# A two-layer decoder trunk in fp32: seven block products instead of eight in part of each down projection

**Profiler page.** How to read it: one execution, slowest core, us unless ns; L and a number is a source line. 1 busy time by engine, 2 the same in 40 slices (tenths; PEclk the granted TensorE clock), 3 DMA queues, 4 the chain that set the end, 5 groups by cost and what they waited for, 6 DMA issues and landing times.

```text
span 2196.3 us, 36637 instructions
## 1 busy us (share of the span) xinstructions
PE 2181.2 (99%) x13844; PEld 1944.0 (89%) x13844; DVE 1456.1 (66%) x2185; ACT 1127.0 (51%) x1881; POOL 110.4 (5%) x104
## 2 busy tenths in 40 slices
PE   9999999999999999999999999999999999999999
PEld 8999888775888899998899998887868889999987
DVE  8888636788666598874388885345266656888732
ACT  6555524476554565563365554245345546555531
POOL 0000000675000000000000000000000000000000
PEclk9999999999999999999999999999999999999999
DMA  4332332221452233332323323322214422333322
GB/s 164 105 105 95 115 106 63 77 77 49 144 165 79 74 115 105 105 105 96 115 87 105 105 95 115 115 81 87 96 36 138 155 79 77 103 105 105 110 99 78
DMA packets 61953, 221.44 MB, mean 101 GB/s; under 512 B 7953, under 2 KB 8081, under 8 KB 61858
## 3 DMA queue, kind: packets, MB, share of 16 engines
q1 hardware_dynamic: 57456, 208.69, 28.9%
q10 hardware_dynamic: 4402, 11.46, 1.5%
HBM read 218.03 MB, written 2.10 MB: 100 GB/s over the span
## 4 chain that ended last, share of the span: by engine, by line
PE 93%; DVE 4%; ACT 1%; POOL 1%; issue 1%; DMA 0%; DVEq 0%; POOLq 0%
PE ps L2099 12%; PE ps L2100 12%; PE ps L2101 12%; PE ps L2195 11%; PE ps L2197 11%; PE ps L2196 11%; PE ps L479 6%; PE ps L480 6%; PE ps L481 6%; PE ps L2035 1%; DVE e_sc L1768 1%; DVE e_max L1767 1%; DVE e_sc L1783 1%; PE ps L2583 0%; PE ps L2560 0%
## 5 line engine op out<-in xcount | busy, mean ns | idle before, releaser
L417 DVE TENSOR_TENSOR w_lo<-w_raw,w_hi 128x1024 fp32r<-128x1024 f32 x204 | 252.5, 1241 | 358.2 <-ACT w_hi L412 357.3
L412 ACT ACTIVATE w_hi<-w_raw 128x1024 fp32r<-128x1024 f32 x210 | 221.6, 1057 | 311.4 <-PE ps L2197 225.4
L2099 PE MATMUL ps<-t_hi,w_hi 128*128 128x256 f32 x1280 | 362.3, 283 | 0.0
L2100 PE MATMUL ps<-t_lo,w_hi 128*128 128x256 f32 x1280 | 362.2, 283 | 0.0
L2101 PE MATMUL ps<-t_hi,w_lo 128*128 128x256 f32 x1280 | 362.2, 283 | 0.0
L2099 PE MATMUL ps<-x_hi,w_hi 128*128 128x256 f32 x960 | 271.7, 283 | 0.0
L2100 PE MATMUL ps<-x_lo,w_hi 128*128 128x256 f32 x960 | 271.7, 283 | 0.0
L2101 PE MATMUL ps<-x_hi,w_lo 128*128 128x256 f32 x960 | 271.7, 283 | 0.0
L1490 DVE TENSOR_TENSOR w_lo<-f,w_hi 128x1024 fp32r<-128x1024 f32 x152 | 186.2, 1225 | 124.0 <-ACT w_hi L840 124.0
L479 PE MATMUL ps<-x_hi,w_hi 128*128 128x256 f32 (+1 forms) x736 | 250.8, 341 | 1.6 <-DVE x_lo L1367 0.9
L480 PE MATMUL ps<-x_lo,w_hi 128*128 128x256 f32 (+1 forms) x736 | 246.0, 334 | 0.0
(11 more groups left out here) (352 smaller groups left out, 4317.8 us busy)
## 6 DMA issues: line engine op xcount, KB each, us to landing
w_raw<-in_wstream SPq DMA_DIRECT2D x310, 512.0 KB, 3.3
w_raw_odd<-in_wstream SPq DMA_DIRECT2D x80, 512.0 KB, 3.3
tmp<-in_post_gains ACTq DMA_DIRECT2D x8, 512.0 KB, 5.1
gain_bc<-in_gains ACTq DMA_DIRECT2D x7, 512.0 KB, 3.8
h<-in_x SPq DMA_DIRECT2D x4, 512.0 KB, 5.7
c_mem<-in_mem ACTq DMA_DIRECT2D x2, 1024.0 KB, 5.8
out_dram<-h SPq DMA_DIRECT2D x3, 512.0 KB, 2.7
c_gain<-in_mem_gains ACTq DMA_DIRECT2D x2, 512.0 KB, 7.5
```

Of the source, the lines that this page charges most:

```text
L412: nc.scalar.activation(weights(v)[0], raw(v), ACT.Copy).then_inc(w_hi_ready, 1)
L417: nc.vector.tensor_tensor(wl, raw(v), wh.bitcast(f32), ALU.subtract).then_inc(w_ready, 1)
L2099: nc.tensor.matmul(dst, wh[:, at], xh[:, b, :], start=first, stop=False, skip_group_check=True)
L2100: nc.tensor.matmul(dst, wh[:, at], xl[:, b, :], start=False, stop=False, skip_group_check=True)
```

**Starting point.**

| | before |
|---|---|
| median of 3 runs | 2197.93 us (2197.74 to 2197.95) |
| span of the profiled execution | 2196.3 us |
| TensorE busy | 2181.2 us, 99% of the span |
| VectorE busy | 1456.1 us, 66% |
| ScalarE busy | 1127.0 us, 51% |
| GpSimd busy | 110.4 us, 5% |
| chain that ended last: TensorE / VectorE | 93% / 4% |
| DMA over the span | 101 GB/s on average |
| mean granted TensorE clock | 0.999 |

**Computes.**

```python
def swiglu(x, w_gu, w_down):
    g, u = jnp.split(x @ w_gu, 2, axis=-1)
    return (jax.nn.silu(g) * u) @ w_down          # (512 x 2816) @ (2816 x 1024)

# in reference(), twice per layer
f = swiglu(rmsnorm(h, g[N_FFN1_PRE]), ffn_w_gu[layer, 0], ffn_w_down[layer, 0])
h = h + 0.5 * rmsnorm(f, g[N_FFN1_POST])
```

**Change tried.** The first 12 of the 22 inner blocks of each down stage are multiplied as 2 x 2 blocks (two halves of the tokens, two halves of the 12 inner blocks, two halves of the output columns) with seven block products; the other ten inner blocks stay plain. A stage now has 31 weight units: 21 of the block products, which feed two token tiles with 12 matmuls, and 10 plain ones with 24. Sums and differences of weights are formed by 12 instructions on GpSimd, of activations by four larger ones on VectorE; the upper and lower parts of the activations are formed unit by unit beside those of the weights. Intermediate products are copied from PSUM to `f` by ScalarE and added by VectorE. Some weight blocks are loaded more than once. The three held-back units are gone; the last product ends the tiles in another order, and in the part that follows, VectorE and ScalarE split the first four weight units and finish sums of the down stage between the steps of the norm.

The core of the diff, with the new order of work per engine (first the tables, then the loads, GpSimd, ScalarE, VectorE and TensorE):

```diff
-    "ffn": [("gate_up", 2 * FT), ("down", FT)],
+    "ffn": [("gate_up", 2 * FT), ("down", 7 * DQ + 2 * (FT // 2 - 2 * DQ))],
...
-            act_hi = part_sb("act_hi", [P, FT, SEQ], f32r)
+            d_a = part_sb("d_a", [P, 9, 4, SEQ // 2], f32r)
+            w_raw_odd = part_sb("w_raw_odd", [P, 2, UW])
...
+        DOWN_LOADS = (5, 4, 5, 5, 4, 4, 4, 1, 1, 1)
+        X4, X5, X6, KEPT = 4, 5, 6, 7
+        FROM_RAW = {0: (0, 1), 1: (1, 1), 2: (2, 1), 3: (3, 1), 4: (X4, 1), 5: (X5, 1), 8: (1, 2), 11: (X4, 2),
+                    14: (0, 3), 15: (1, 3), 16: (2, 3), 20: (X4, 3), 21: (2, 4), 22: (X6, 3), 23: (3, 4), 24: (1, 4),
+                    25: (X5, 4), 26: (0, 5), 27: (X4, 4), 28: (X6, 4), 29: (3, 5), 30: (2, 5)}
+        FROM_T1, FROM_T2 = {6: 0, 9: 1, 13: 2}, {7: 0, 10: 1, 12: 2}
+        FROM_T3, FROM_T4 = {17: 0, 18: 1, 19: 2}, {28: 0, 29: 1, 30: 2}
+        A_OF = {0: (0, 0), 1: (2, 0), 2: (4, 0), 3: (6, 0), 4: (8, 0), 5: (10, 0), 6: (0, 1), 7: (0, 0), 9: (2, 1),
+                10: (2, 0), 12: (4, 0), 13: (4, 1), 17: (0, 1), 18: (2, 1), 19: (4, 1), 20: (6, 0), 22: (8, 0),
+                24: (10, 0), 28: (6, 1), 29: (8, 1), 30: (10, 1)}
+        A_SLOT = {k: (0, 3, 7, 1)[n % 4] for n, k in enumerate(sorted(A_OF))}
+        PLAIN_A = {8: 0, 11: 1, 14: 2, 15: 3, 16: 4}
...
+            def down_loads(i):
...
+                sp.wait_ge(prod, 5 * (SEVENS[i] + FT))
+                load(X4, B21 + 1)
+                load(X5, B21 + 2)
+                load(KEPT, B11)
+                load(X6, B12)
+                load(KEPT + 1, B11 + 1)
+                load(KEPT + 2, B11 + 2)
+                split(0)
+                load(0, B22)
+                split(1)
+                load(1, H0)
...
+                def first_form(q, place, n):
+                    loaded(KEPT + q, 1)
+                    loaded(place, n)
+                    nc.gpsimd.tensor_tensor(down_temp(q), down_place(place), down_place(KEPT + q), ALU.subtract)\
+                        .then_inc(d_t, 1)
+
+                def second_form(q, place, n):
+                    loaded(place, n)
+                    pool.wait_ge(d_t, t0 + 2 * q + 1)
+                    nc.gpsimd.tensor_tensor(down_place(KEPT + q), down_place(place), down_temp(q), ALU.subtract)\
+                        .then_inc(d_t, 1)
...
+                first_form(0, X6, 1)
+                second_form(0, 0, 2)
+                first_form(1, 2, 2)
+                second_form(1, 3, 2)
+                read(6)
+                first_form(2, X5, 2)
+                second_form(2, X6, 2)
+                read(9)
+                third_form(0, X4, 3, 3, 3)
+                read(13)
+                third_form(1, X6, 3, X5, 3)
+                read(17)
+                third_form(2, 1, 4, 0, 4)
+                fourth_form(0, X6, 4)
+                fourth_form(1, 3, 5)
+                fourth_form(2, 2, 5)
...
+            def down_split(i, k):
+
+                v, t0 = U[i, "down"] + k, 4 * DQ * nffn[i]
+                if k >= SLOTS:
+                    act.wait_ge(w_free, LAST_USE[v] + 3)
+                if k in A_OF:
+                    b, half = A_OF[k]
+                    if k in FROM_T1:
...
+                nc.scalar.activation(weights(v)[0], down_source(k), ACT.Copy).then_inc(w_hi_ready, 1)
...
+                def hold(k, tiles, half, b):
+                    act.wait_ge(w_free, d0 + k + 3)
+                    nc.scalar.activation(f[:, tiles:tiles + 2, half * SEQ:(half + 1) * SEQ], ps[:, b:b + 2, :],
+                                         ACT.Copy).then_inc(d_kept, 1)
+
+                down_split(i, 4)
+                down_split(i, 5)
+                hold(2, 0, 0, 6)
+                for k in range(6, 16):
+                    down_split(i, k)
+                hold(12, 0, 1, 6)
+                down_split(i, 16)
+                hold(13, 2, 1, 0)
+                for k in range(17, 23):
+                    down_split(i, k)
+                hold(19, 2, 0, 6)
+                post_square(i, 0, 0)
+                post_square(i, 0, 1)
+                for k in range(23, 29):
+                    down_split(i, k)
...
+                elif parts[i - 1][0] == "ffn":
+                    u0 = U[i, UNITS[parts[i][0]][0][0]]
+                    post(i, 0)
+                    update(i, 0)
+                    down_split(i - 1, 29)
+                    scale(0)
+                    post(i, 1)
+                    update(i, 1)
+                    down_split(i - 1, 30)
+                    scale(1)
+                    sum_c22(i - 1)
+                    split_lo(dve, u0)
+                    half_sums(i - 1, 2, 4)
+                    store_half(i - 1, 0, 2)
+                    store_half(i - 1, 0, 3)
+                    lower(0)
+                    sum_c21(i - 1, 2)
+                    split_lo(dve, u0 + 1)
+                    lower(1)
+                    post(i, 2)
+                    split_lo(dve, u0 + 2)
+                    update(i, 2)
+                    sum_c21(i - 1, 3)
+                    post(i, 3)
+                    split_lo(dve, u0 + 3)
+                    update(i, 3)
+                    scale(2)
+                    scale(3)
+                    lower(2)
+                    lower(3)
...
+                a11, a21 = (act_part(0, half, 2 * DQ) for half in range(2))
+                a12, a22 = (act_part(2 * DQ, half, 2 * DQ) for half in range(2))
+
+                dve.wait_ge(d_s, c0 + 1)
+                read(2)
+                nc.vector.tensor_tensor(a11, a21, a11, ALU.subtract).then_inc(d_s, 1)
+                down_split(i, 4)
+                down_split(i, 5)
+                dve.wait_ge(d_s, c0 + 2)
+                read(5)
+                nc.vector.tensor_tensor(a12, a12, a11, ALU.subtract).then_inc(d_s, 1)
+                down_split(i, 6)
+                down_split(i, 7)
...
+                for k in range(26, 29):
+                    down_split(i, k)
+                dve.wait_ge(d_full, 2 * nffn[i] + 1)
+                sum_c(i, slice(0, 2), slice(0, 2), 1, 2)
...
+                def strassen(k, b, tiles=(0, 1), start=False, stop=False):
+                    wh, wl = weights(d0 + k)
+                    hi, lo = split_a(k)
+                    for t in tiles:
+                        for j in range(2):
+                            at, tokens = slice(j * SEQ, (j + 1) * SEQ), slice(t * P, (t + 1) * P)
+                            last = matmuls(bank(b + t), hi[:, j, tokens], lo[:, j, tokens], wh[:, at], wl[:, at],
+                                           start and j == 0, stop and j == 1)
+                    return last
...
+                unit(0)
+                strassen(0, 6, start=True).then_inc(w_free, 1)
+                unit(1)
+                strassen(1, 6).then_inc(w_free, 1)
+                unit(2)
+                strassen(2, 6, stop=True).then_inc(w_free, 1)
+                pe.wait_ge(gu_free, n0 + FT + 1)
+                unit(3)
+                strassen(3, 4, start=True).then_inc(w_free, 1)
+                unit(4)
+                strassen(4, 4).then_inc(w_free, 1)
+                unit(5)
+                strassen(5, 4).then_inc(w_free, 1)
+                pe.wait_ge(gu_free, n0 + FT + 2)
+                unit(6)
+                strassen(6, 0, start=True).then_inc(w_free, 1)
+                held(1)
+                unit(7)
+                strassen(7, 6).then_inc(w_free, 1)
...
+                unit(17)
+                strassen(17, 6).then_inc(w_free, 1)
+                unit(18)
+                strassen(18, 6).then_inc(w_free, 1)
+                unit(19)
+                strassen(19, 6, stop=True).then_inc(w_free, 1)
...
+                unit(28)
+                strassen(28, 2, (0,))
+                unit(29)
+                strassen(29, 2, (0,))
+                unit(30)
+                strassen(30, 2, (0,), stop=True).then_inc(d_full, 1)
+                if i + 1 < NP:
+                    turn_x(i + 1, 0)
+                strassen(28, 2, (1,)).then_inc(w_free, 1)
+                strassen(29, 2, (1,)).then_inc(w_free, 1)
+                if i + 1 < NP:
+                    turn_x(i + 1, 1)
+                strassen(30, 2, (1,), stop=True).then_inc(w_free, 1)
```

More of the change, by code:

```diff
@@ L90, in trunk @@
         f = sb("f", [P, TT, DM])
+        with ExitStack() as early:
+            d_x = early.enter_context(nc.sbuf_tensor("d_x", [P, 8, UW], f32))
         x_hi = sb("x_hi", [P, KT, SEQ], f32r)
@@ L229, in trunk @@
         u_sum = sem("u_sum")
-        act_ready = sem("act_ready")
+        d_in = [sem(f"d_in{n}") for n in range(10)]
+        d_s = sem("d_s")
+        d_t = sem("d_t")
+        d_kept = sem("d_kept")
+        d_full = sem("d_full")
+        d_c = sem("d_c")
         o_full = sem("o_full")
@@ L297, in trunk @@
                         continue
-                    late = q - (k - late_units(i)) if seg in ("down", "out") else -1
+                    late = q - (k - late_units(i)) if seg == "out" else -1
```

(259 more changed lines are left out.)

185 lines of the change are left out of this document (139 added, 46 removed).

**Predicted.** TensorE was taken to bound the down stages; -32.3 us for fewer matmuls, +22 at three boundaries and +1 at the end sum to -9, or 2189 us. The prediction was 2188 us, range 2177 to 2203.

**Outcome.** The edit cost 1.6% of the run time.

The kernel with the change takes 2231.27 us (median of 4 runs, 2230.43 to 2236.21) against 2197.94 us before: a ratio of 1.0156, 95% interval 1.0143 to 1.0170. It is slower by 33.3 us.

The account below looks back on a forecast made before the run.

Parts of the forecast that it names:

- 36 fewer matmuls in each stage, at 0.224 us, 32.3 us in all: Down stages: 252 block-product matmuls instead of 288 in each, 144 fewer in all, saving 32.3 us on the path setting the end.
- Inside the stage little should come back: Down stages: TensorE needs 2.7 us per product unit, VectorE's two splits 1.9 us, so VectorE should keep up.
- needed late enough: Down stages: GpSimd's 12 sums at 2.45 us each, 29 us of a 110 us stage, should not delay TensorE.
- 7 to 8 us at each of three boundaries, and about 1 us at the end: After down stages: TensorE waits 1 to 2 us (last product unit), 3 (next part's first unit), 3.5 (its second tile pair).
- The stretch from 1163 to 1180 us that was read as a boundary: Profile before the change: taken as a boundary where TensorE worked through 17.0 of 17.0 us.
- The strongest way to the other side: Down stages: VectorE's splits, sums and ScalarE hand-overs pace 21 product units at 3.2 us, adding 42 us, about 2231; slower 0.14.

**Why the prediction was wrong.**

The prediction said 2188 us, range 2177 to 2203, with 70% for faster; measured were 2231.27 us, against 2197.94 before.

**The main cause.** The twelve sums of weights per down stage run on GpSimd at the same time as VectorE's splits, and the two do not run side by side: where they meet, a VectorE subtraction that takes 0.69 or 1.22 us alone takes 2.88 or 3.38, and TensorE waits for the splits (27.0 us in the four stages) and runs behind the waits at the lower clock (about 8 us more). With these sums cut to 8 columns the kernel took 2195.4 us, 36 us less; with them formed on VectorE itself, 2202.3 us, 29 us less. That the sums come late is not the main part: made as chains of 14 GpSimd instructions of 8 columns, the first six of a stage came later still (28 us behind the first one's start instead of 21), but left VectorE at its pace, and the kernel took 2201.1 us. GpSimd was meant as spare capacity, but VectorE was busy for 98.3 us of the first stage with the sums on GpSimd and for 88.2 us with the sums on VectorE.

The Trainium skill, "SBUF — State Buffer", section "Who interferes with whom", says that a VectorE instruction with two inputs in SBUF contends with a GpSimd instruction that reads SBUF, and calls the port pair that they share an exclusive lock. The trace agrees: a meeting lengthened VectorE's subtractions by 2.0 to 2.2 us, whatever their own size, where a GpSimd subtraction of this size takes 2.45 us alone.

Point by point:

- **36 fewer matmuls in each stage, at 0.224 us, 32.3 us in all**: right in size (the matmuls start 0.2267 us apart, which makes 32.6). With GpSimd's sums cut to 8 columns the four stages took 29.6 us less than before in all.
- **"Inside the stage little should come back", with VectorE needing 1.9 us for a unit and GpSimd's sums "needed late enough"**: this is the step that failed. It priced both engines by their durations alone, 1.23 and 2.45 us, and added neither to the other. A split of a product unit became as much as 6.3 us (2.88 + 3.38) where six sums follow each other early in the stage, against the 2.7 us for which a unit keeps TensorE. The stages came out 6.7 us longer in all instead of 32 shorter. The price of VectorE's work without the hold-up was right: with the sums cut to 8 columns a unit's two splits took 1.22 + 0.69 us and a sum of activations 1.75, VectorE was busy for 75 us of the first stage, and TensorE waited 2.5 us for splits in all four.
- **"7 to 8 us at each of three boundaries, and about 1 us at the end"**: near in time, in part by luck. From the last down matmul to the last matmul of the next part's first four units the boundaries lengthened by 7.9, 8.1 and 8.0 us, and the end by 1.8 us. The shares were not as laid out: the wait for the last product unit, still inside the stage, was 0.5 to 1.5 us, for the first unit of the next part 1.6 to 1.8 us instead of 3, and for the second pair of tiles 2.8 to 5.5 us instead of 3.5. The clock was left out: of the 24.0 us, TensorE was idle for 16.7 us more and busy for 7.3 us more with the same matmuls, at a granted clock of 0.90 to 0.95 instead of 1.00. The four weight splits are only part of it: with the sums and these splits all cut to 8 columns the kernel took 2186.9 us, 8.4 less than with the sums alone cut. The stretch from 1163 to 1180 us that was read as a boundary lies inside the next part's gate and up stage; at the second boundary itself (1100.56 to 1125.46 us) TensorE was busy without a gap too, so the sum did not suffer.
- **The strongest way to the other side, 2231 us by splits and hand-overs that pace all 21 product units at 3.2 us instead of 2.7**: the time is the measured one, the mechanism is not. No steady pace was lost: TensorE waited in one place of about 15 us in each stage, where six GpSimd sums follow each other, and hardly elsewhere; with the sums cut to 8 columns the same splits and hand-overs kept their pace.

Put together, in us: -32.6 (144 matmuls at 0.2267) + 24.0 (boundaries) + 2.4 (the rest, the end among it) would have been -6, not far from the -9 that was predicted; the 39.3 that came back inside the stages made it +33. Even with the sums cut to 8 columns the change was worth only about 2 us (2195.4 against 2197.6), since the boundaries ate three quarters of the gain.

**What to carry to other kernels.**

Before moving elementwise work from VectorE to GpSimd, look whether VectorE has two-input SBUF work in the same microseconds: then the work may not be taken off it. Here a sum that VectorE forms in 1.22 us cost it 1.9 us once moved away (98.3 instead of 75.0 us busy for twelve sums). Look for VectorE durations in the trace that differ by nearly a whole GpSimd instruction (2.2 of 2.45 us here). And when a stage is made shorter, see what ran hidden behind its last units: here three boundaries paid 24 us of a 32 us gain.

**What the runs showed of the hardware that was not expected.**

- Two-input VectorE subtractions and GpSimd subtractions, all in SBUF, took turns by whole instructions: 0.69 became 2.88 us, 1.22 became 3.38, 1.75 (1536 columns) became 3.77, while the GpSimd sum grew from 2.45 to as much as 5.05 us.
- GpSimd instructions of 8 columns in chains left VectorE at its pace (activation splits of 0.70 us instead of 0.69), but were held up themselves: mostly 0.20 us each, 0.32 to 0.38 on average, the longest 3.1.
- Behind waits of 2.0 to 3.4 us inside the stages some matmuls ran at the lower clock (0.43 us apart instead of 0.227): 39 in the four stages, about 8 us on top of the waits.
